# Attention scores: the low part of the rotary keys on 128 rows instead of 64

**Trace summary.** One profiled execution on the slowest core, in us unless ns is written; L12 is line 12 of the kernel. 1 busy time (PEld: TensorE's weight loads), 2 busy tenths in 40 slices (PEclk: granted clock), 3 DMA queues, 4 the chain that ended last, 5 costly groups with the idle time before them and its releaser, 6 DMA issues. The chain is left out here.

```text
span 2502.4 us, 37039 instructions
## 1 busy us (share of the span) xinstructions
PE 2324.3 (93%) x15280; PEld 2231.9 (89%) x15280; DVE 1058.9 (42%) x1734; ACT 747.2 (30%) x1860; POOL 463.2 (19%) x287
## 2 busy tenths in 40 slices
PE   6899999999999999999299996879999995999997
PEld 5899999999999999999299995778888884999997
DVE  3321355455545311111377774554455451334343
ACT  4211110111111110110367763324444441333343
POOL 1111122122212111110335553100000000111111
PEclk8999999999999999999599998989999996999999
DMA  5212212222221222220545533442222109848474
GB/s 164 73 61 75 69 61 69 77 69 65 72 77 62 89 64 68 77 65 30 126 98 131 126 74 100 156 147 69 61 80 69 61 36 299 251 123 277 123 202 123
DMA packets 329781, 257.73 MB, mean 103 GB/s; under 512 B 32605, under 2 KB 308398, under 8 KB 326318
## 3 DMA queue, kind: packets, MB, share of 16 engines
q1 hardware_dynamic: 301806, 219.33, 30.9%
q10 hardware_dynamic: 27808, 36.03, 4.0%
HBM read 192.42 MB, written 62.91 MB: 102 GB/s over the span
## 5 line engine op out<-in xcount | busy, mean ns | idle before, releaser
L457 PE MATMUL proj_acc<-proj_hn_hi,proj_w_hi 128*128 128x352 f32 (+1 forms) x2352 | 763.3, 325 | 7.0 <-DVE proj_hn_lo L338 6.0
L457 PE MATMUL proj_acc<-proj_hn_lo,proj_w_hi 128*128 128x352 f32 (+1 forms) x2352 | 755.7, 321 | 0.0
L457 PE MATMUL proj_acc<-proj_hn_hi,proj_w_lo 128*128 128x352 f32 (+1 forms) x2352 | 755.3, 321 | 0.0
L457 PEld LDWEIGHTS proj_acc<-proj_hn_hi,proj_w_hi 128*128 128x128 f32 (+1 forms) x2352 | 440.4, 187 | 8.6 <-issue 6.5
L457 PEld LDWEIGHTS proj_acc<-proj_hn_lo,proj_w_hi 128*128 128x128 f32 (+1 forms) x2352 | 441.3, 188 | 0.6
L457 PEld LDWEIGHTS proj_acc<-proj_hn_hi,proj_w_lo 128*128 128x128 f32 (+1 forms) x2352 | 440.1, 187 | 0.9
L2071 PE MATMUL mixo_acc<-mixo_m_hi,mixo_w_hi 128*128 128x384 f32 (+1 forms) x768 | 253.5, 330 | 30.9 <-DMA mixo_m_lo<-scratch_mix 21.1
L218 POOL TENSOR_TENSOR proj_w_raw<-proj_w_raw,all_cols 128x2048 f32<-128x2048 f32 (+1 forms) x49 | 175.6, 3585 | 420.1 <-DMA proj_w_raw<-in_w_in 420.1
L2071 PE MATMUL mixo_acc<-mixo_m_hi,mixo_w_lo 128*128 128x384 f32 (+1 forms) x768 | 249.0, 324 | 0.0
L2071 PE MATMUL mixo_acc<-mixo_m_lo,mixo_w_hi 128*128 128x384 f32 (+1 forms) x768 | 248.7, 324 | 0.0
L369 DVE TENSOR_TENSOR proj_act_out<-proj_acc,proj_rstd_b 128x352 f32<-128x352 f32 (+1 forms) x75 | 39.1, 523 | 367.6 <-PE proj_acc L457 355.2
(11 more groups left out here) (288 smaller groups left out, 3535.6 us busy)
## 6 DMA issues: line engine op xcount, KB each, us to landing
proj_w_raw<-in_w_in SPq DMA_DIRECT2D x48, 1024.0 KB, 5.5
mixo_w_raw<-in_w_out SPq DMA_DIRECT2D x48, 1024.0 KB, 6.0
scratch_qkv<-proj_act_out ACTq DMA_DIRECT2D x24, 529.5 KB, 2.8
gdn_qkv<-scratch_qkv SPq DMA_DIRECT2D x8, 1536.0 KB, 8.3
gdn_Lrep<-scratch_blocks SPq DMA_DIRECT2D x18, 512.0 KB
scratch_gate<-proj_act_out ACTq DMA_DIRECT2D x16, 528.0 KB, 2.7
mixo_y<-in_x_prompt SPq DMA_DIRECT2D x8, 1024.0 KB, 8.9
out_y_prompt<-mixo_y SPq DMA_DIRECT2D x8, 1024.0 KB, 5.2
```

The lines of the kernel that those rows point to most:

```text
L457: last = pe.matmul(acc[b][c][0:n, 0:NW], w[:, b, k, 0:n], h[:, k, cut(c)], start=(k == 0 and i == 0), stop=(k == KT - 1 and i == 2))
```

**Old kernel.**

| what | value |
|---|---|
| time, median of 3 runs | 2508.93 us (2507.69 to 2510.35) |
| span of the profiled execution (no separate time of it is given) | 2502.4 us |
| TensorE matmul busy | 2324.3 us (93%) |
| VectorE / ScalarE busy | 1058.9 us (42%) / 747.2 us (30%) |
| mean granted TensorE clock | 0.965 |

**Reference program.**

```python
def mla_attend(q_lat, q_rope, q_pos, c_kv, k_rope, k_pos):
    ...
        s = (jnp.einsum('bqhr,bkr->bhqk', ql, c_kv)
             + jnp.einsum('bqhd,bkd->bhqk', qr, k_rope)).astype(jnp.float32) * scale
        visible = k_pos[None, :] < ((qp // CHUNK) + 1)[:, None] * CHUNK
        s = jnp.where(visible[None, None], s, -jnp.inf)
        p = jax.nn.softmax(s, axis=-1).astype(c_kv.dtype)
        return jnp.einsum('bhqk,bkr->bqhr', p, c_kv)
    ...
```

**Patch.**

`kr_lo` is allocated with 128 rows in place of 64; its rows 64 to 127 are set to zero once, by VectorE at the start of the stage that makes queries and keys, and its rows 0 to 63 are written as before. The fifth score product takes all 128 rows of `qr` and `kr_lo`; the sum is the same, as the added rows are multiplied by zero.

```diff
--- before.py
+++ after.py
@@ -1364,6 +1364,7 @@
                 act(f"hi1_{k}")
                 DVE.done(dve.tensor_tensor(kv_lo[:, k, 0:T], raws[:, 1, k], kv_hi[:, k, 0:T].bitcast(F32), ALU.subtract), 0, f"lo1_{k}")
 
+            dve.memset(kr_lo[ROPE:].bitcast(F32), 0.0)
             split(0)
             for k in range(C_TILES):
                 act(f"hi0_{k}")
@@ -1380,7 +1381,7 @@
                 DVE.done(dve.tensor_tensor(kv_lo[:, :, at], bank(f"past{t}")[:, :].rearrange("p (k n) -> p k n", k=4),
                                            kv_hi[:, :, at].bitcast(F32), ALU.subtract), 0, f"past{t}")
             act("krdup")
-            DVE.done(dve.tensor_tensor(kr_lo[:, T:], bank("krp")[0:ROPE, 0:PAST], kr_hi[0:ROPE, T:].bitcast(F32), ALU.subtract), 0, "krp")
+            DVE.done(dve.tensor_tensor(kr_lo[0:ROPE, T:], bank("krp")[0:ROPE, 0:PAST], kr_hi[0:ROPE, T:].bitcast(F32), ALU.subtract), 0, "krp")
             for u in range(U):
                 if u + 2 < U:
                     split(u + 2)
@@ -1412,7 +1413,7 @@
                 if u == 5:
                     norm(0)
                     act("krhi")
-                    DVE.done(dve.tensor_tensor(kr_lo[:, 0:T], kr[0:ROPE], kr_hi[0:ROPE, 0:T].bitcast(F32), ALU.subtract), 0, "krlo")
+                    DVE.done(dve.tensor_tensor(kr_lo[0:ROPE, 0:T], kr[0:ROPE], kr_hi[0:ROPE, 0:T].bitcast(F32), ALU.subtract), 0, "krlo")
                 if 6 <= u < 9:
                     norm(u - 5)
                 for k in {9: (0, 1), 10: (2,), 11: (3,)}.get(u, ()):
@@ -1511,7 +1512,7 @@
         s = Space(nc, ctx, "mla")
         kv_hi, kv_lo = (s.sb(n, [P, C_TILES, KEYS], F32R) for n in ("kv_hi", "kv_lo"))
         kr_hi = s.sb("kr_hi", [P, KEYS], F32R)
-        kr_lo = s.sb("kr_lo", [ROPE, KEYS], F32R)
+        kr_lo = s.sb("kr_lo", [P, KEYS], F32R)
         latents_and_queries(nc, a, d, cols, ident, out, kv_hi, kv_lo, kr_hi, kr_lo)
 
         w_raw = s.sb("w_raw", [P, 2, 2, C_TILES, P])
@@ -1811,7 +1812,7 @@
                         for j, (ww, xx) in enumerate(THREE):
                             pe.matmul(dst, (q_hi, q_lo)[ww][:, h % 2, at], (k_hi, k_lo)[xx][:, h % 2, keys], start=(j == 0), stop=False)
                         pe.matmul(dst, qr[:, h % 2, at], kr_hi[:, keys], start=False, stop=False)
-                        last = pe.matmul(dst, qr[0:ROPE, h % 2, at], kr_lo[:, keys], start=False, stop=True)
+                        last = pe.matmul(dst, qr[:, h % 2, at], kr_lo[:, keys], start=False, stop=True)
                     PE.done(last, i, "S")
                 if live(i - 3):
                     n, b = TILE[(i - 3) % NT][1], (i - 3) % 2
```

**Estimate beforehand.** TensorE was taken to bound the attention; 104 x 0.28 + 32 x 0.11 = 32.6 us saved, with new waits and transpose wins cancelling, gave 2476 us, range 2468 to 2488 us.

**After the run.** Faster: a run takes 1.0% less time than it did.

The kernel takes 2481.32 us in the median (2480.55 to 2484.81, 4 runs), the kernel before 2508.69 us (2507.69 to 2510.35, 4 runs) on the same chip: 27.4 us, or 1.1%, less. The ratio estimated from the runs is 0.9900, not quite that of the two medians, with a 95% interval of 0.9888 to 0.9912; that would be 25 us (22 to 28), so the gain is known to within some 3 us. The profiled execution has a span of 2478.9 us (2502.4 us before).

What follows compares the result with a forecast made beforehand.

Steps and rivals of the forecast that it cites:

- TensorE sets the pace: Attention stage: TensorE busy 356.29 of 360 us, so a microsecond off its stream shortens the kernel by nearly a microsecond.
- a way into the 64 rows: Step from fourth to fifth score product: 0.31 us would fall to 0.23 us, 0.08 us in each of 104 blocks.
- a way out: Step from the fifth score product to what follows: 0.43 us would fall to 0.23 us, 0.20 us in each of 104 blocks.
- a slow first step of the next block: First 128-row product after the 64-row one: 0.34 us would fall to 0.23 us, 0.11 us in 32 blocks, 3.5 us.
- such waits: Attention, small tiles, most in the last head: some waits on ScalarE and VectorE come to light, taken to cancel transpose wins.
- a small win at the transposes: Transposes behind the other 72 blocks may win a little too, unsized, taken to cancel the waits that come to light.
- the memset would cost nothing: Stage ahead of the attention: the added memset of 64 rows costs nothing, as VectorE is busy 78.51 of 144 us.
- the way to the other side: Attention clock granted at only 0.90: shortened stage of about 327 us would take 364 us, kernel about 2513 us.

**Why the prediction was right, and where its sum was off.**

The main cause of the 27.4 us is the change between 64 and 128 rows on TensorE. Each block of the scores is five matmuls, and the fifth stood on 64 rows between products of 128. In all 104 blocks of the kernel before its weight load began only with its own matmul (1 to 2 ns ahead), and so did the load of whatever came behind it; in the changed kernel the load of the fifth product starts 58 to 234 ns ahead. The steps into that product, out of it and of the first product behind it took 26.4 us more before than after, 0.25 us for each block on average. With the fifth product on 128 rows all steps between score products of 512 columns are 0.23 us, but for the first step of a tile, and the attention falls from 356.2 to 330.8 us between its first and last score product, 25.4 of the 27.4 us.

That the change is the cause, and not the 64-row product itself, is shown by the kernel before with the two fifth products of a wide tile side by side: with 32 excursions to 64 rows fewer and every product as before it took 11.9 us less (ratio 0.9958, 0.9943 to 0.9973). Not every difference of height is paid for: with the fifth product on 96 rows the kernel took 2482.78 us, as with 128 rows. The Trainium skill, page "TensorEngine Tiling (Array Packing)", section "Key Properties", says that changing the tiling mode drains TensorE. The trace agrees in so far as the step into the 64 rows is 0.09 us longer and the step out of them up to 0.20 us; a drain has no row of its own in it.

Point by point:

- That TensorE sets the pace in the attention was right: it was busy for 356 of 360 us, and nearly all that its stream lost was gained by the kernel.
- The sum was 32.6 us: a way into the 64 rows (0.08 us), a way out (0.20 us), both in each of the 104 blocks, and a slow first step of the next block (0.11 us) in 32. The term that was off is the way out, put at 20.8 us in all. It measured 6.37 + 7.11 = 13.5 us, 7.3 us less. The 0.20 us was read from a block of 512 columns, and holds there (0.42 to 0.23 us). Behind narrower blocks there was less to win: 0.16 us for 256 columns (0.31 us before, 0.15 us in the median after) and 0.11 us for 288 (0.24 to 0.13 us). By width, 3.4 of the 7.3 us are missing behind the blocks of 384 columns, 1.8 us behind 128, 1.0 us behind 256, 0.8 us behind 288 and 0.3 us behind 512.
- About half of that way out is something else than the prediction said. With the two fifth products side by side, the step between them was 0.34 us and not 0.23 us, and the step out of the second 0.32 us and not 0.42 us. So the first step behind a change is slow both ways, and in the kernel before it fell together with the way out. The sum is the same.
- Some of the way out became a wait. Behind the 16 blocks of 384 columns the steps out sum to 5.9 us before and 6.1 us after, though eight of these steps fell from 0.37 to 0.17 or 0.18 us. In the second tile of seven heads the step is 0.52 to 0.54 us. There the transpose of the output waits for ScalarE's copy of it, as this timeline of the changed kernel shows (start us, duration us, engine):

```profile
1751.71 0.11 DVE L1734 MEMSET mla_scores<- 64x64 f32 x1 [1.19 <-PE mla_scores L1815]
1751.85 1.23 DVE L1737 TENSOR_REDUCE mla_nm<-mla_scores 128x1 f32<-128x1024 f32 x1
...
1753.11 1.12 ACT L1661 ACTIVATE mla_probs<-mla_scores,mla_nm 128x1024 f32<-128x1024 f32 x1 [3.19 <-DVE mla_nm L1737]
...
1754.11 0.34 PE L1815 MATMUL mla_scores<-mla_kr_lo,mla_qr 128*128 128x384 f32 x1
...
1754.22 0.36 ACT L1676 ACTIVATE mla_o_tok<-mla_o,mla_inv 128x128 f32<-128x128 f32 x1
...
1754.63 0.33 PE L1821 MATMUL mla_work<-all_ident,mla_o_tok 128*128 128x128 f32 x1 [0.18 <-ACT mla_o_tok L1676]
```

  The copy stands in ScalarE's queue behind the exponentials of 1024 keys, these behind VectorE's maximum, and that behind the scores of the first tile (VectorE waits for them until 1751.71); so this chain does not become shorter by what TensorE saves between the scores and the transpose, and TensorE meets it 0.35 us early. The prediction had seen such waits coming, but looked for most of them in the last head and set them against a small win at the transposes.
- The two other terms held. The way in was put at 0.08 us x 104 = 8.3 us and measured 9.4 us (0.08 to 0.09 us at every width); the slow first step of a block behind another block was put at 3.5 us and measured 3.5 us. So 26.4 us of the three terms' 32.6 us came, and further waits less the win at the transposes took another 1.0 us. The prediction let these two cancel. The measured time, 2481.32 us, is 5.3 us above the forecast of 2476 us and inside its range of 2468 to 2488 us: the mechanism was right, one term too large.
- That the memset would cost nothing was right: 1.15 us on VectorE ahead of its first weights, and the stage that holds it took 146.0 us up to the first score product, against 146.5 us.
- The clock, the way to the other side, did not fall: 1.00 in the attention before and after.
- With the fifth product left out altogether (its share of the scores missing) the kernel took 2469.75 us, 13.0 us less than with it on 96 rows on the same chip, though 18.8 us of steps were taken away. So after the change the fifth product still has a price, and the waits begin to take a good part of every further gain.

The profiles leave 2.0 us of the 27.4 us outside the attention. They don't place it, and it may be no gain at all: apart from the attention the profiled span of after is 1.9 us longer, runs of one kernel differ by 3 to 4 us, and the estimated ratio of 0.9900 would make the whole gain 25 us.

**What to carry to other kernels.**

Where matmuls of 64 and of 128 rows alternate in a stream that TensorE bounds, read the steps between their starts, not their durations: a product of 64 rows amid products of 128 was no cheaper than they, and the way in and out cost 0.28 us in blocks of 512 columns (0.10 us more where another block followed) and 0.25 us on average over all widths. Fill the operands up with zero rows, set once, or put the products of one height side by side; here the first brought 27.4 us and the second alone 11.9 us. Take the price of such a step for each width of the blocks, and expect a part of the gain to come back as waits where another engine's queue was only just in time.

**What the runs showed of the hardware that was not expected.**

A product of 96 rows between products of 128 has the plain step of 0.23 us, and the kernel took 2482.78 us with it (ratio 0.9907, 0.9893 to 0.9922, against 0.9900 with 128 rows). So it is not any difference of height that is paid for; where between 64 and 96 rows the price begins was not measured.

The price of a change is the same both ways. With two 64-row products side by side the steps were 0.32 us in, 0.34 us between them and 0.32 us out: 0.09 us over each change, and 0.10 us on the first step behind it.

Weight loads for score products of the same 128 rows and 512 columns begin a whole step (0.23 us) ahead of their matmul, during the one before. The Trainium skill, page "TensorE: Matmul & The Clock Gate", section "The mechanism", says in its list of what overlaps that a load overlaps a running matmul only when the row groups differ. Here the loads overlap with equal rows, and the load of 64 rows behind a product of 128 (1705.88 us, with its own matmul) does not; so as a rule on row groups alone it does not fit this trace, and the measurement decides. The same section also has loads pulled ahead when they go to a background weight buffer; the loads with equal rows would fit that, but no run here shows the buffer.
